# Scatter of the expert outputs and the decay rows as split fp32r matmuls

## The diff under test

The scatter matrix holds zeros and ones in a tile of the rounded format; the expert output is split by ACT (hi) and DVE (lo), and each of the four scatter products is two fp32r matmuls. The gate is applied by DVE where it adds the result to the sum, one of four tiles a step over steps 1 to 4. PE scatters behind back() and not behind front(). ACT copies the hi part of the expert output ahead of the front conversion, in the same step 0 as before. The decay rows are split into hi and lo by DVE, once a layer, and broadcast by two fp32r matmuls a head.

```diff
+SUMS = ((5, 1, 1), (2, 0, 0), (3, 0, 1), (7, 1, 0))
...
                 for h in range(4):
-                    last = mm(PS[:, h // 2, (h % 2) * T:(h % 2 + 1) * T],
-                              cst("ident", 32, 4 * i + h, 1).to_broadcast([32, P]), dt_rows[:, 4, :],
-                              start=(h % 2 == 0), stop=True, skip_group_check=True)
+                    for part, cum in enumerate((cum_hi, cum_lo)):
+                        last = mm(PS[:, h // 2, (h % 2) * T:(h % 2 + 1) * T],
+                                  row_pick[:, 4 * i + h:4 * i + h + 1].to_broadcast([32, P]), cum,
+                                  start=(h % 2 == 0 and part == 0), stop=True, skip_group_check=True)
...
             def scatter_sum():
-                pe.wait_ge(s["y_copied"], n.due("y_copied"))
+                pe.wait_ge(s["y_split"], n.due("y_split"))
                 pe.wait_ge(s["scatter_ready"], n.due("scatter_ready"))
-                for bank, t, b in ((2, 0, 0), (3, 0, 1), (7, 1, 0), (5, 1, 1)):
-                    last = mm(PS[:, bank, :], scatter[:, t * P:(t + 1) * P], y_exp[:, 512 * b:512 * (b + 1)],
-                              start=True, stop=True, skip_group_check=True)
+                for bank, t, b in SUMS:
+                    for part, y in enumerate((y_hi, y_lo)):
+                        last = mm(PS[:, bank, :].rearrange("p (k n) -> p k n", k=4), scatter[:, t * P:(t + 1) * P],
+                                  y[:, 4 * b:4 * b + 4, :], start=(part == 0), stop=(part == 1), skip_group_check=True)
...
                 front()
-                if scatters:
-                    scatter_sum()
-                    zero_sum()
                 turn_hidden()
...
                 back()
                 if scatters:
-                    pe.wait_ge(s["sum_added"], n.due("sum_added"))
+                    scatter_sum()
+                    zero_sum()
                 down()
...
             def y_copy():
                 act.wait_ge(s["down_used"], n.peek("down_used"))
-                fn(y_exp, PS[:, 0:2, :].rearrange("p b n -> p (b n)"), ACT.Copy).then_inc(s["y_copied"], n.one("y_copied"))
+                fn(y_hi, PS[:, 0:2, :].rearrange("p b (k n) -> p (b k) n", n=P), ACT.Copy).then_inc(s["y_copied"], n.one("y_copied"))
...
                 hidden_high()
+                if copies:
+                    y_copy()
                 high("front", (j + 1) % STEPS)
                 silu()
...
                 high("back", (j + 1) % STEPS)
-                if copies:
-                    y_copy()
                 high("down", j)
...
+                v.tensor_copy(row_pick, cst("ident", 32, 0, 32))
+                then(v.tensor_copy(cum_hi, cum))
+                tt(cum_lo, cum, cum_hi.bitcast(F32), SUB)
...
-                    ins = ts(pick[:, 2 + t, :], cst("iota", P, 0, P), cur[:, 2 + t:3 + t], cur[:, 4 + t:5 + t], EQ, MULT)
+                    ins = ts(pick[:, 2 + t, :], cst("iota", P, 0, P), cur[:, 2 + t:3 + t], None, EQ)
...
+            def y_low():
+                dve.wait_ge(s["y_copied"], n.due("y_copied"))
+                tt(y_lo, PS[:, 0:2, :].rearrange("p b (k n) -> p (b k) n", n=P), y_hi.bitcast(F32), SUB)\
+                    .then_inc(s["y_split"], n.one("y_split"))
+
+            def add(i):
+                bank, t, b = SUMS[i]
+                if i == 0:
+                    dve.wait_ge(s["scattered"], n.due("scattered"))
                 part = moe_sum[:, t, 512 * b:512 * (b + 1)]
-                return tt(part, part, PS[:, bank, :], ADD)
+                ins = stt(part, PS[:, bank, :], cur[:, 4 + t:5 + t], part, MULT, ADD)
+                if i == 3:
+                    ins.then_inc(s["sum_added"], n.one("sum_added"))
...
                 hidden_low()
-                if adds:
-                    add_bank_5()
+                if splits:
+                    y_low()
                 low("front", (j + 1) % STEPS)
```

More of the change, by code:

```diff
@@ L135 @@
         "front_ready": 11, "back_ready": 11, "down_ready": 11, "x_ready": 2, "staged": 11, "hidden_ready": 11,
-        "sum_added": 2, "picked": 1, "y_copied": 1, "scatter_ready": 1, "down_used": 11, "gathered": 1,
+        "sum_added": 1, "picked": 1, "y_split": 1, "scatter_ready": 1, "down_used": 11, "gathered": 1,
         "front_used": 11, "back_used": 11, "hidden_turned": 11, "scatter_turned": 1, "scattered": 1, "raw_a":
@@ L139 @@
         "down_in_1": 64, "down_in_2": 48, "hi_ready": 33, "xh_ready": 2, "moe_silu": 11, "kh_ready": 11,
-        "dve_step": 1},
+        "y_copied": 1, "dve_step": 1},
     "pass": {
         "front_ready": 88, "back_ready": 88, "down_ready": 88, "x_ready": 16, "staged": 88, "hidden_ready": 88,
-        "sum_added": 16, "picked": 9, "y_copied": 8, "scatter_ready": 8, "down_used": 88, "gathered": 8,
+        "sum_added": 8, "picked": 9, "y_split": 8, "scatter_ready": 8, "down_used": 88, "gathered": 8,
         "front_used": 88, "back_used": 88, "hidden_turned": 88, "scatter_turned": 8, "scattered": 8, "raw_a":
@@ L146 @@
         "back_in_2": 768, "down_in_1": 512, "down_in_2": 384, "hi_ready": 264, "xh_ready": 16, "moe_silu": 88,
-        "kh_ready": 88, "dve_step": 10},
+        "kh_ready": 88, "y_copied": 8, "dve_step": 10},
     "layer": {
@@ L317, in build @@
         pick = wk(4096, 4, P)
-        scatter = wk(4608, T)
-        y_exp = wk(5120, 2 * 512)
+        scatter = k_hi[:, 2, :]
+        y_hi, y_lo = x_hi[:, :, P:T], x_lo[:, :, P:T]
         moe_sum = flat(U5[:, :, :]).rearrange("p (t n) -> p t n", t=2)
@@ L350, in build @@
         dt_rows = rows[0:32]
+        cum_hi, cum_lo, row_pick = k_hi[0:32, 0, :], k_lo[0:32, 0, :], k_hi[0:32, 1, 0:32]
         s5row = flat(XC[0:32, 8:17, :]).rearrange("p (a n) -> p a n", n=P)
@@ L367, in build @@
                  "rope_ang rope_table rope_psum roped mixed logits gate_diff route_exp masks_ready ranks routed "
-                 "picked gathered scattered scatter_turned scatter_ready hidden_ready hidden_turned kh_ready y_copied sum_added "
+                 "picked gathered scattered scatter_turned scatter_ready hidden_ready hidden_turned kh_ready y_copied y_split sum_added "
                  "z_tanh moe_silu front_in_1 back_in_1 down_in_1 front_in_2 back_in_2 down_in_2 front_ready back_ready down_ready front_used back_used down_used "
@@ L1138, in _ @@
             with n.loop(pe, passes, "pass"):
-                pe.wait_ge(s["sum_added"], n.due("sum_added"))
+                pe.wait_ge(s["sum_added"], n.peek("sum_added"))
                 gather(turned=False)
@@ L2276, in hidden_low, with step @@
                    k_hi[:, 0:2, 0:P].bitcast(F32), SUB).then_inc(s["staged"], n.one("staged"))
-            def add(t, b, bank):
-                part = moe_sum[:, t, 512 * b:512 * (b + 1)]
-                return tt(part, part, PS[:, bank, :], ADD)
[L2282 to L2291, removed]
+            def y_low():
[6 more added lines that the diff above has]
+                    dve.wait_ge(s["scattered"], n.due("scattered"))
+                part = moe_sum[:, t, 512 * b:512 * (b + 1)]
+                ins = stt(part, PS[:, bank, :], cur[:, 4 + t:5 + t], part, MULT, ADD)
+                if i == 3:
+                    ins.then_inc(s["sum_added"], n.one("sum_added"))
+            def step(j, inputs=False, splits=False, adds=None):
                 hidden_low()
-                if adds:
-                    add_bank_5()
+                if splits:
+                    y_low()
                 low("front", (j + 1) % STEPS)
@@ L2301, in step @@
                 low("down", j)
[L2302 to L2306, removed]
+                if adds is not None:
+                    add(adds)
+            dve.sem_inc(s["sum_added"], 1)
+            n.given["sum_added"] += 1
             dve.sem_inc(s["hidden_ready"], 1)
@@ L2317, in _ @@
                 low("back", 1)
-                step(1)
+                for j in range(1, 5):
+                    step(j)
                 with n.loop(dve, N_EXPERTS - 1, "expert") as e:
-                    for j in range(2, STEPS - 1):
+                    for j in range(5, STEPS - 1):
                         step(j)
@@ L2325, in _ @@
                     step(0)
-                    step(1, adds=True)
-                for j in range(2, STEPS - 1):
+                    step(1, splits=True, adds=0)
+                    for j in range(2, 5):
+                        step(j, adds=j - 1)
+                for j in range(5, STEPS - 1):
                     step(j)
@@ L2333, in _ @@
                 hidden_low()
-                add_bank_5()
-                add_rest()
+                y_low()
+                for i in range(4):
+                    add(i)
                 dve.wait_ge(s["sum_added"], n.last("sum_added"))
```

## The program it belongs to

```
def ssd_chunked(xdt, adt, bmat, cmat):
...
    a_cum = jnp.cumsum(A, axis=-1)
    decay_in = jnp.exp(segsum(A))
...
def moe_swiglu(x, w_router, w_gu, w_down):
    logits = jnp.einsum('bsd,de->bse', x, w_router).astype(jnp.float32)
    top_logits, top_idx = lax.top_k(logits, TOP_K)
    top_gates = jax.nn.softmax(top_logits, axis=-1)
    gates = jnp.sum(jax.nn.one_hot(top_idx, N_EXPERTS, dtype=jnp.float32) * top_gates[..., None], axis=-2)
    out = jnp.zeros_like(x)
    for e in range(N_EXPERTS):
        out = out + gates[..., e:e + 1] * swiglu_2(x, w_gu[e], w_down[e])
    return out
```

## The kernel as it stood

| what | value |
|---|---|
| median of 3 runs | 3182.82 us |
| profiled execution | 3183.69 us |
| its span | 3181.7 us |
| PE, DVE, ACT busy | 95%, 70%, 52% |
| granted clock, mean | 0.974 |
| PE busy from 460 to 465 us | 3.39 of 5.00 us |
| the scatter's passes (L1111) | x64, 592 ns mean |
| the decay's passes (L799) | x128, 374 ns median |

### One profiled run, no edit

The page is one execution under the profiler, slowest core; times in us unless marked ns, Lnnn a source line. Parts: engine busy times, 40 slices in busy tenths (PEclk is TensorE's granted clock), DMA queues, the critical chain, the costliest instruction groups (busy, mean ns, idle before and its releaser), DMA issues.

```text
span 3181.7 us, 52486 instructions
## 1 busy us (share of the span) xinstructions
PE 3007.6 (95%) x20975; PEld 2690.0 (85%) x20975; DVE 2235.2 (70%) x2629; ACT 1664.3 (52%) x1822; POOL 74.2 (2%) x68
## 2 busy tenths in 40 slices
PE   8998899999989988898999999999799999999997
PEld 7998898988989988887989897999577877787776
DVE  5778975755556779856555546555668888888887
ACT  4444466334444344564344444444456776677665
POOL 0000004000000000021000000000000000000000
PEclk9998999999999988999999999999999999999999
DMA  7453342446545533342545543555079999999995
GB/s 235 165 165 97 95 142 94 136 149 187 191 162 171 189 102 106 98 129 98 177 155 198 181 173 110 198 182 170 32 240 367 343 334 349 327 327 344 350 327 200
DMA packets 488735, 619.91 MB, mean 195 GB/s; under 512 B 34689, under 2 KB 439059, under 8 KB 488595
## 3 DMA queue, kind: packets, MB, share of 16 engines
q1 hardware_dynamic: 488595, 617.91, 59.0%
HBM read 616.81 MB, written 1.05 MB: 194 GB/s over the span
## 4 chain that ended last, share of the span: by engine, by line
PE 78%; DVE 14%; ACT 5%; issue 3%; DVEq 0%; DMA 0%; SPq 0%; ACTq 0%
PE PS L1076 13%; PE PS L617 12%; PE PS L618 12%; PE PS L619 12%; PE PS L670 12%; DVE w_lo L1610 3%; PE PS L1101 3%; PE PS L1103 3%; PE PS L1102 3%; ACT w_hi L1176 2%; PE PS L1053 1%; ACT w_hi L1542 1%; PE PS L1111 1%; PE PS L761 1%; PE PS L799 1%
## 5 line engine op out<-in xcount | busy, mean ns | idle before, releaser
L617 PE MATMUL PS<-x_hi,w_hi 128*128 128x256 f32 x3360 | 972.4, 289 | 15.6 <-DVE x_lo L2077 8.4
L618 PE MATMUL PS<-x_hi,w_lo 128*128 128x256 f32 x3360 | 963.0, 287 | 0.0
L619 PE MATMUL PS<-x_lo,w_hi 128*128 128x256 f32 x3360 | 961.9, 286 | 0.0
L1610 DVE TENSOR_TENSOR w_lo<-raw,w_hi 128x2048 fp32r<-128x2048 f32 x313 | 711.7, 2288 | 325.6 <-ACT w_hi L1176 325.1
L1176 ACT ACTIVATE w_hi<-raw 128x2048 fp32r<-128x2048 f32 x313 | 598.6, 1913 | 395.6 <-PE PS L670 247.1
L617 PEld LDWEIGHTS PS<-x_hi,w_hi 128*128 128x128 f32 x3360 | 657.7, 196 | 26.3 <-issue 13.3
L618 PEld LDWEIGHTS PS<-x_hi,w_lo 128*128 128x128 f32 x3360 | 658.2, 196 | 1.9
L619 PEld LDWEIGHTS PS<-x_lo,w_hi 128*128 128x128 f32 x3360 | 657.4, 196 | 0.0
L1076 PE MATMUL PS<-w_hi,x_hi 128*128 128x512 f32 x704 | 284.3, 404 | 2.8 <-DVE stage L2271 2.1
L1076 PE MATMUL PS<-w_lo,x_hi 128*128 128x512 f32 x704 | 275.7, 392 | 0.0
L1076 PE MATMUL PS<-w_hi,x_lo 128*128 128x512 f32 x704 | 274.4, 390 | 0.0
(11 more groups left out here) (403 smaller groups left out, 4606.1 us busy)
## 6 DMA issues: line engine op xcount, KB each, us to landing
XC<-in_w_gu_moe_dram SPq DMA_DIRECT2D x176, 512.0 KB, 9.1
raw<-in_w_gu_moe_dram SPq DMA_DIRECT2D x132, 512.0 KB, 8.0
raw<-in_w_in_dram SPq DMA_DIRECT2D x64, 1024.0 KB, 5.7
raw<-in_ffn_w_gate_dram SPq DMA_DIRECT2D x44, 1024.0 KB, 5.2
raw<-in_ffn_w_up_dram SPq DMA_DIRECT2D x44, 1024.0 KB, 6.3
raw<-in_ffn_w_down_dram SPq DMA_DIRECT2D x44, 1024.0 KB, 4.9
raw<-in_w_down_moe_dram SPq DMA_DIRECT2D x32, 1024.0 KB, 10.3
G<-in_w_down_moe_dram SPq DMA_DIRECT2D x32, 1024.0 KB, 9.5
```

The source lines that it names most:

```text
L617: mm(dst, w_hi[:, slot, w0:w0 + P], hi, start=start, stop=False, skip_group_check=True)
L618: mm(dst, w_lo[:, slot, w0:w0 + P], hi, start=False, stop=False, skip_group_check=True)
L619: return mm(dst, w_hi[:, slot, w0:w0 + P], lo, start=False, stop=True, skip_group_check=True)
L1610: tt(w_lo[:, slot, :], raw[:, slot, :], w_hi[:, slot, :].bitcast(F32), SUB)\
```

## On the chip

Slower: a run takes 0.96% more time than it did.

The changed kernel takes 3212.38 us (median of 4 runs, 3204.9 to 3215.61), the kernel before beside it 3181.7 us: a ratio of 1.0096, interval 1.0083 to 1.0109, slower by some 31 us. The profiled execution spans 3208.7 us, against 3181.7 us, with a mean granted clock of 0.967 against 0.974.

A forecast was written before the change was run, and what follows sets the result against it. The prediction took PE to bound the kernel in both places, with conversions a little ahead. Its terms summed as 39 + 10 - 14 - 15 = about +20 us, so 3203 us, range 3190 to 3222; chance of slower 0.83.

The forecast's parts named there:

- The hole of 5.6 us at 7 boundaries, 39 us: Expert boundaries: ACT idles until the last down, then copy and conversions run in a row; PE stands still, 39 us lost.
- Half clock behind the hole, some 1.5 us a boundary, 10 us: Behind each expert boundary's gap: idle PE falls to half clock, adding about 1.5 us a boundary, 10 us lost.
- A later wait takes some back: After the expert boundary: the later wait for the split output takes back some of the 10 us clock loss; no size given.
- Scatter, 14 us gained: Expert scatter: eight split passes take about 1.8 us instead of 3.60, saving 1.8 us for each of 8 experts.
- Decay, 15 us gained: Decay broadcast: split passes of 256 columns take half of 0.23 us, saving about 1 us in each of 16 pieces.

## Looking back

### Why the prediction was right about the direction and the hole, and too high on the gains

The main cause of the measured outcome: the copy of the expert output now stands ahead of the next front conversion in ACT's program, but can't start before the expert's last down is done. ACT, which had been converting ahead of PE, sits idle for some 5 us at each of 7 expert boundaries (5.14 us at one of them); PE then waits 5.68 us for the chain copy, front conversion, lo part, hidden tile, and runs its next 6 to 13 passes at half clock. With the copy alone put back in its old place the kernel took 3156.78 us, not 3212.38 us; with the copy alone moved in the kernel before it took 3231.26 us, not 3182.44 us. Two opposite trials give a cost of 49 to 56 us. By the length of the expert stage in the traces it is 48.9 us in the first and 56.3 us in the second.

- *The hole of 5.6 us at 7 boundaries, 39 us.* Right: 5.68 us, 39.7 us in seven waits. One link was missing, the hidden tile (0.41 us on DVE) that PE waits for ahead of front and that stands behind the front tile's lo part. The Trainium skill, "PSUM — Partial Sum Buffer", section "Engine vs sequencer instructions", says that the queues of ScalarE and VectorE are strict FIFO; the trace agrees: the front conversion, which in the kernel before had started 5.24 us ahead of the copy, stood behind it here until the last down was done.
- *Half clock behind the hole, some 1.5 us a boundary, 10 us.* Right in kind, too low: at a boundary with twelve slow passes, 0.43 us apart where they were 0.23 us apart, they are 2.4 us, and keeping PE busy in the hole with dummy matmuls brought the time down to 3194.28 us, 18.1 us, or 15.0 us by the length of the expert stage in the two traces (887.9 to 872.9 us).
- *A later wait takes some back.* Right: with the copy in its old place PE waits 1.02 us ahead of the scatter for the lo part of the output; behind the hole that wait is absent. So hole and clock together, 8.1 us at one boundary, cost 6.9 us an expert in the mean. That take-back had no size in the forecast: at 7 boundaries it is some 7 us, about what the clock was priced too low, and so the loss as a whole came out at the 49 us forecast (48.9 us) partly by luck.
- *Scatter, 14 us gained.* Too high: in the chain of work the eight passes take 1.81 us instead of 3.43 us, 1.6 us less and not 1.8, as the 3.60 us that the forecast started from hold the tail of the last pass. With the copy in its old place an expert became 1.4 us shorter and the expert stage 10.0 us (849.0 to 839.0 us). PE then waits 1.02 us ahead of the scatter, but it waits less for the lo part of the hidden tile: over some six experts its waits are 8.0 us in sum, and were 7.5 us before.
- *Decay, 15 us gained.* This is the term that was mis-sized most. It took PE as bound all through the pieces and took over the passes' saving, put at 1 us, whole. Measured alone on the kernel before, the split decay saved 0.8 us a piece on the passes and 0.47 us in the length of a piece; of this 4.0 us over both layers were left at the first gather, against a profile of the same program up to there but for the decay (13.9 us against another such profile), and 2 to 10.5 us in time. PE began to wait for DVE to take the piece's output, 2.0 us more in a layer; where the rest goes is not shown.

With the loss near 49 us as forecast and the gains at 14 to 26 us, not 29 us, the sum comes out higher than the forecast 3203 us; the measured 3212.38 us lies inside its range of 3190 to 3222 us. The upper end of the gains is the whole change without the copy's move (3156.78 us against 3182.44 us, 25.7 us); the lower one is the 10.0 us of the expert stage and the 4.0 us of the decay in the traces. What the remaining 12 us are is not settled: the stretch between the two layers' state-space parts, whose code the change leaves alone, took 839.6 us in the profile of the kernel before and 833.9 us in that of the kernel with only the copy moved.

### What to carry to other kernels

An engine that runs in order should be given an instruction that waits for a late producer behind all that the other engines need before that: with the copy put behind the front and back conversions in ACT's program, this change gains 25.7 us instead of losing 31. Ask of each moved instruction when its input is ready, not only how long it takes; here 1 us of copy cost 7 us an expert. And a gap of PE can cost more than its length: read the granted clock behind it, and add the slow passes to the sum.

### What the runs showed of the hardware

A gap on PE did not always bring the clock down. The kernel before has a gap of 1.61 us at the entry to the state-space part of the first layer (PE waits for DVE's dt_tok), which ends at 463.71 us; behind it the stretch from 465 to 470 us shows 0.67. The kernel with only the copy moved runs the same program there and has a gap of 1.60 us, which ends at 463.19 us; its row for the same stretch shows 1.00:

```profile
465.00:470.00 5.00, 5.00 (x39) 4.61 (x38) 2.52 (x4) 4.66 (x13) 1.86 (x2) 1.00 0.50 140
```

In the changed kernel the seven gaps of 5.7 us at the expert boundaries were all followed by slow passes, but by 6 at one and 13 at another. So equal gaps in the same code cost different amounts. And code that a change doesn't touch can shift by some 10 us from one profile to the next: the first gather starts at 2332.7 us in the profile of before and at 2322.3 us in that of the kernel with only the copy moved, though both run the same program up to there.
